# Attention rebuilt inside an encoder layer: loads in place of swap matmuls, the query's root inside the exponential, values stationary, probabilities divided on GpSimd

## What was changed

Each sequence's k is loaded straight into both halves of the partitions, and a second time, as q is, with the halves of every head swapped, so the swap matmuls and the copies of k go; loads go by sequence. The gains of q_norm and k_norm are folded into the tables of cosine and sine. Means of squares are taken with the squares as the stationary operand and tokens on partitions; the root of q becomes the scale of the exponential, the root of k is spread by transposes and multiplied in. GpSimd multiplies the probabilities by the reciprocal of their sum before they are transposed; the transposes of a group's four heads share a bank, and the values are the stationary operand, so the product comes out transposed and the transposes behind it go. Scores run two groups ahead in place of one, with three score buffers. The diff, cut to its core:

```diff
@@ -1038,70 +1034,111 @@
...
+                def raw(s):
+                    for half in range(2):
+                        sp.dma_start(core.k_both[half * HD:(half + 1) * HD, :, by_sequence(s)],
+                                     k_rows[:, :, by_sequence(s)]).then_inc(k_in[s], 16)
+                    sp.dma_start(core.qk[:, :, by_sequence(s)], q_rows[:, :, by_sequence(s)]).then_inc(q_in[s], 16)
+
+                def swapped(s):
+                    for at in range(0, P, HALF):
+                        sp.dma_start(k_sw[at:at + HALF, :, by_sequence(s)],
+                                     k_rows[(at % HD) ^ HALF:((at % HD) ^ HALF) + HALF, :, by_sequence(s)])\
+                            .then_inc(k_sw_in[s], 16)
+                    for at in range(0, P, HALF):
+                        sp.dma_start(q_sw[at:at + HALF, :, by_sequence(s)],
+                                     q_rows[at ^ HALF:(at ^ HALF) + HALF, :, by_sequence(s)])\
+                            .then_inc(q_sw_in[s], 16)
+
+                raw(0)
+                swapped(0)
+                sp.dma_start(vx, v_rows).then_inc(v_in, 16)
+                raw(1)
+                swapped(1)
 
...
-                        sp.wait_ge(x_used, NQKT - NQT)
-                        for kv in range(HKV):
-                            for half in range(2):
-                                k = k_raw[HD * (kv % 2):HD * (kv % 2) + HD, kv // 2, :]
-                                sp.dma_start(core.k_both[half * HD:(half + 1) * HD, kv, :], k).then_inc(k_copied, 16)
                     if 2 <= i < 2 + D // ZW:
                         zeros(i - 2)
...
+                def means(n):
+
+                    kind, s, first, count = SQUARES[n]
+                    pe.wait_ge(sq_ok, n + 1)
+                    at = C_HEADS - C_LATE + (2 if kind == "k" else 0)
+                    for i in range(count):
+                        column = (HQ if kind == "k" else 0) + 2 * (first + i)
+                        for j, t in enumerate(tiles_of(s)):
+                            part = square[n % 2][:, i * SEQS[s] + j * P:i * SEQS[s] + (j + 1) * P]
+                            last = pe.matmul(core.bank[4 + s][:, t * MW + column:t * MW + column + 2], part,
+                                             core.late[:, at:at + 2], start=True, stop=True)
+                    last.then_inc(mean_mm, 1)
+
+                def spread_roots(r):
+
+                    pe.wait_ge(rk_ok, r + 1)
+                    for t in (2 * r, 2 * r + 1):
+                        for kv in range(HKV):
+                            last = pe.transpose(core.bank[RK_BANK[t]][:, kv * P:(kv + 1) * P], spread[:, t % 2, kv, :],
+                                                core.ident)
+                        last.then_inc(rk_mm, 1)
+
...
+                def turned(g, b):
+                    n = BLOCK0[g] + b
+                    if n >= 2:
+                        pe.wait_ge(t_free, n - 1)
+                    for c in range(QPK):
+                        at = (c % 2) * 2 * P + (c // 2) * P
+                        last = pe.transpose(core.bank[4 + n % 2][:, at:at + P],
+                                            score[g % NS3][:, c, b * P:(b + 1) * P], core.ident)
+                    last.then_inc(t_mm, 1)
+
+                def values(g):
+                    t, kv = GROUPS[g]
                     lo, n = window(t)
-                    pe.wait_ge(t_free, ORDER["probs", t, kv, m] + 1)
-                    if head % 8 == 0 and t >= 1:
-                        pe.wait_ge(o_ok, 2 * t - 1 + head // 8)
-                    at = (head % 8) * HD
+                    if g:
+                        pe.wait_ge(o_ok, g)
+                    else:
+                        pe.wait_ge(left, 2 * OPEN_PIECES - 1)
                     for b in range(n):
-                        last = pe.matmul(core.bank[4 + head // 8][:, at:at + HD],
-                                         pT[m % 4][:, b * P:(b + 1) * P],
-                                         core.v[:, lo + b, kv * HD:(kv + 1) * HD], start=(b == 0), stop=(b == n - 1))
+                        pe.wait_ge(t_free, BLOCK0[g] + b + 1)
+                        for half in range(2):
+                            last = pe.matmul(core.bank[PV_BANK][half * HD:(half + 1) * HD, 0:2 * P],
+                                             core.v[:, lo + b, kv * HD:(kv + 1) * HD],
+                                             pT[(BLOCK0[g] + b) % NPT][:, half * 2 * P:(half + 1) * 2 * P],
+                                             start=(b == 0), stop=(b == n - 1))
                     last.then_inc(pv_mm, 1)
...
+                for u in range(6):
...
+                for n in range(FIRST_MEANS):
+                    means(n)
...
+                unit(6)
+                for n in range(FIRST_MEANS, len(SQUARES)):
+                    means(n)
...
+                for r in range(NT // 2):
+                    spread_roots(r)
+                    if r < 2:
+                        unit(7 + r)
+                pe.wait_ge(k_ok, 4)
                 scores(0)
-                for r, (kind, t, j, m) in enumerate(PLAN):
-                    if kind == "probs":
-                        if m % QPK == 0:
-                            more = m // QPK + 1 < len(GROUPS)
-                            if more:
-                                scores(m // QPK + 1, range(2))
-                            for u in UNITS_AT[m // QPK]:
-                                unit(u)
-                            if more:
-                                scores(m // QPK + 1, range(2, QPK))
-                        if r >= 2:
-                            pe.wait_ge(t_free, r - 1)
-                        pe.wait_ge(p_ok, m + 1)
-                        for b in range(window(t)[1]):
-                            last = pe.transpose(core.bank[2 + r % 2][:, b * P:(b + 1) * P],
-                                                score[(m // QPK) % 2][:, m % QPK, b * P:(b + 1) * P], core.ident)
-                        last.then_inc(t_mm, 1)
-                        if m >= 2:
-                            values(m - 2)
-                    else:
-                        if t == NT - 1 and j == 0:
-                            values(NT * HQ - 2)
-                            values(NT * HQ - 1)
-                        pe.wait_ge(t_free, r - 1)
-                        pe.wait_ge(o_ok, 2 * t + j + 1)
-                        for c in range(4):
-                            last = pe.transpose(core.bank[2 + r % 2][:, c * P:(c + 1) * P],
-                                                o[t % 2][:, (4 * j + c) * P:(4 * j + c + 1) * P], core.ident)
-                        last.then_inc(t_mm, 1)
+                scores(1)
+                pe.wait_ge(k_ok, NT)
+                for g, (t, kv) in enumerate(GROUPS):
+                    pe.wait_ge(norm_ok, g + 1)
+                    for b in range(2):
+                        turned(g, b)
+                    if g + 2 < NGR:
+                        scores(g + 2)
+                    for b in range(2, window(t)[1]):
+                        turned(g, b)
+                    for u in UNITS_AT[g]:
+                        unit(u)
+                    values(g)
...
+                        act.activation(p, p, ACT.Exp, bias=neg[:, t, h + c:h + c + 1], scale=q_scale[:, t, h + c:h + c + 1],
...
+                for g, (t, kv) in enumerate(GROUPS):
+                    for n in range(BLOCK0[g], BLOCK0[g + 1]):
+                        act.wait_ge(t_mm, n + 1)
+                        if n >= NPT:
+                            act.wait_ge(pv_mm, GROUP_OF[n - NPT] + 1)
+                        act.activation(pT[n % NPT], core.bank[4 + n % 2][:, :], ACT.Copy).then_inc(t_free, 1)
+                    if g + 2 < NGR:
+                        probabilities(g + 2)
+                    for u in UNITS_AT[g]:
+                        leave(u)
...
+                def sine(j):
+                    x = q_sw[:, 2 * j:2 * j + 2, by_sequence(1)]
+                    pool.tensor_tensor(x, x, over(core.sin, 2, 1), ALU.mult).then_inc(sin_ok, 1)
+
+                def normed(g):
+                    t, kv = GROUPS[g]
+                    pool.wait_ge(den_ok, g + 1)
+                    width = window(t)[1] * P
+                    p = score[g % NS3][:, :, 0:width]
+                    pool.tensor_tensor(p, p, den[:, t, QPK * kv:QPK * (kv + 1)].unsqueeze(2).to_broadcast([P, QPK, width]),
+                                       ALU.mult).then_inc(norm_ok, 1)
+
                 clear_passed(core, pool)
-                for i in range(NQKT):
-                    cosine(i)
-                for i in range(2, ATT_SIDES):
-                    lower_piece(pool, core, ATT_PIECE + RING + i)
+                pool.wait_ge(tables_ok, 1)
+                cosine("k", 0, 0, HKV, 1)
+                lower_piece(pool, core, ATT_PIECE + RING)
+                cosine("q", 0, 0, NQT, FIRST_MEANS)
```

(163 more changed lines are left out.)

240 lines of the change are left out of this document (78 added, 162 removed).

## The computation

```python
q = apply_rope(rmsnorm(q, q_norm), cos, sin)      # 16 heads of 64
k = apply_rope(rmsnorm(k, k_norm), cos, sin)      # 4 heads of 64
sc = einsum('bqkgd,bskd->bkgqs', qb, kb) * HEAD_DIM ** -0.5   # blocks of 128, keys within +-128
sc = where(valid, sc, NEG_INF)
m = maximum(max(sc, -1), sink)
p = exp(sc - m)
p = p / (sum(p, -1) + exp(sink - m))
attn = einsum('bkgqs,bskd->bqkgd', p, vb)
...
x = x + (sigmoid(gate_a) * (attn @ w_out_attn) + sigmoid(gate_s) * (ssm @ w_out_ssm)) @ w_o
x = x + hier_moe(rmsnorm(x), ...)                 # 32 experts, top 2
```

## Baseline

| | us |
|---|---|
| median of 3 executions (lowest, highest) | 2015.57 (2014.43, 2025.21) |
| span of the profiled execution | 2017.1 |
| TensorE busy over the span | 1821.3 (90%) |
| VectorE, ScalarE, GpSimd busy | 1305.0, 1020.7, 658.3 |
| first unit of the attention stage on TensorE | starts at 757.49 |
| first instruction behind the attention stage | starts at 1022.66 |

### Its profile

The page is one execution under the profiler, slowest core; times in us unless marked ns, Lnnn a source line. Parts: engine busy times, 40 slices in busy tenths (PEclk is TensorE's granted clock), DMA queues, the critical chain, the costliest instruction groups (busy, mean ns, idle before and its releaser), DMA issues. The chain is left out here.

```text
span 2017.1 us, 26318 instructions
## 1 busy us (share of the span) xinstructions
PE 1821.3 (90%) x9522; PEld 1439.4 (71%) x9522; DVE 1305.0 (65%) x1359; ACT 1020.7 (51%) x1593; POOL 658.3 (33%) x374
## 2 busy tenths in 40 slices
PE   4898998999999989899999899894999999999993
PEld 3777876887778765577778788773677777777772
DVE  2676865884886671734345446415888888888885
ACT  4243533443354343156676421323577777778771
POOL 5247637555664871300034431310000111001100
PEclk7999999999999998899989999886999999999997
DMA  3242433435335343311146453334899999999995
GB/s 112 67 129 75 128 110 92 125 102 146 103 107 139 114 137 143 99 51 58 61 152 194 149 188 110 122 126 176 302 354 370 373 375 372 374 370 374 370 375 202
DMA packets 228111, 379.52 MB, mean 188 GB/s; under 512 B 14576, under 2 KB 176624, under 8 KB 203312
## 3 DMA queue, kind: packets, MB, share of 16 engines
q1 hardware_dynamic: 220272, 363.45, 52.5%
q0 software_dynamic: 7168, 12.60, 1.8%
q10 hardware_dynamic: 576, 2.18, 0.3%
HBM read 333.94 MB, written 55.25 MB: 193 GB/s over the span
## 5 line engine op out<-in xcount | busy, mean ns | idle before, releaser
L2067 DVE TENSOR_TENSOR e_w_low<-e_raw,e_w_high 128x2048 fp32r<-128x2048 f32 x190 | 426.5, 2285 | 62.1 <-ACT e_w_high L2063 62.1
L523 POOL TENSOR_TENSOR w_w_low<-w_raw,w_w_high 128x1024 fp32r<-128x1024 f32 x92 | 251.3, 2733 | 451.6 <-ACT w_w_high L518 451.6
L185 PE MATMUL bank<-h_high,w_w_high 128*128 128x256 f32 x960 | 338.3, 352 | 32.0 <-ACT ssd_conv_in L802 16.8
L2063 ACT ACTIVATE e_w_high<-e_raw 128x2048 fp32r<-128x2048 f32 x190 | 349.7, 1914 | 0.0
L185 PE MATMUL bank<-h_low,w_w_high 128*128 128x256 f32 x960 | 328.5, 342 | 0.0
L185 PE MATMUL bank<-h_high,w_w_low 128*128 128x256 f32 x960 | 328.0, 342 | 0.0
L185 PEld LDWEIGHTS bank<-h_high,w_w_high 128*128 128x128 f32 x960 | 187.8, 196 | 66.5 <-issue 30.7
L2079 PE MATMUL bank<-e_w_high,e_xT_high 128*96 128x512 f32 x512 | 207.0, 404 | 3.2 <-DVE e_xT_low L2160 1.6
L2079 PE MATMUL bank<-e_w_high,e_xT_low 128*96 128x512 f32 x512 | 203.5, 397 | 0.0
L946 DVE SCALAR_TENSOR_TENSOR ssd_xc<-ssd_conv_in,ssd_conv_p,ssd_xc 128x774 f32<-128x774 f32 x144 | 196.2, 1362 | 10.8
L2079 PE MATMUL bank<-e_w_low,e_xT_high 128*96 128x512 f32 x512 | 202.6, 396 | 0.0
(11 more groups left out here) (296 smaller groups left out, 3609.6 us busy)
## 6 DMA issues: line engine op xcount, KB each, us to landing
e_raw<-in_w_gate SPq DMA_DIRECT2D x64, 1024.0 KB, 7.4
e_raw<-in_w_up SPq DMA_DIRECT2D x64, 1024.0 KB, 7.7
e_raw<-in_w_down SPq DMA_DIRECT2D x64, 1024.0 KB, 6.8
w_raw<-in_w_in SPq DMA_DIRECT2D x68, 512.0 KB, 3.9
ssd_decays<-decay_sums SPq DMA_DIRECT2D x48, 512.0 KB, 6.4
projected<-ssd_side SPq DMA_DIRECT2D x36, 384.0 KB, 2.5
w_raw<-in_w_out_ssm SPq DMA_DIRECT2D x16, 512.0 KB, 4.2
y_ssd<-ssd_y SPq DMA_DIRECT2D x24, 256.0 KB, 2.4
```

Of the source, the lines that this page charges most:

```text
L185: last = pe.matmul(out, lhs[k][a], rhs[k][b], start=(k == 0 and m == 0), stop=(k == n - 1 and m == 2))
L523: pool.tensor_tensor(self.pair[u].low[:, :, :], self.raw[u][:, :, :], self.pair[u].high[:, :, :].bitcast(F32), ALU.subtract).then_inc(self ...
L2063: act.activation(pair[n].high[:, :], core.raw[c][:, :], ACT.Copy).then_inc(high_ok, 1)
L2067: dve.tensor_tensor(pair[n].low[:, :], core.raw[c][:, :], pair[n].high[:, :].bitcast(F32), ALU.subtract).then_inc(low_ok, 1)
```

## Timing with the edit

Change in run time: -1.4%.

The changed kernel takes 1989.85 us (median of 4 executions, 1985.76 to 1992.9) against 2017.55 us for the kernel before (4 executions, 2014.43 to 2025.21): a ratio of 0.9856, 95% interval 0.9831 to 0.9880, or 27.7 us less. The profiled execution took 1990.16 us, its span is 1988.3 us.

The account below looks back on a forecast made before the run. The prediction took the changing stage to be bound by TensorE and the waits that feed it. Gains of 30 us in the opening and 6 us in the groups sum to 36 us, 2015.6 to 1980 us, range 1955 to 2002.

Parts of the forecast that it names:

- the stage lies on the path to the end: Attention stage: bound by TensorE and its feeding waits; the next stage starts when it ends, so savings shorten the kernel.
- The opening: Before the first transposes of probabilities: the rotation's matmuls and copies go, replacements come in; a gain of 30 us.
- the 27 us: Opening: estimate for late means, spreading k's root (24 transposes), a longer way into the first group, and side units.
- the rotation: Kernel before, first rotation matmul (793.54 us) to first transposes of probabilities (850.61 us): 57 us, about 9 us side units.
- The product with the values: Groups: 448 short records, 61.2 us of TensorE, become 224 of 256 columns at 0.21 us, 48 us; no great saving.
- The groups: The 24 groups after the opening: 6 to 15 us saved, part going into waits; counted as a gain of 6 us.
- the chain of a group: Groups, scores to transposes with GpSimd's multiply: some 11 to 13 us; two groups ahead hide about 13.
- The strongest way to a slower end: Groups: VectorE and GpSimd slow each other, link 18 us or more, group 9 us or more; about 50 us lost, 2030 us.

## Looking back

### Why the prediction was right on the outcome, and where its terms were off

The kernel was forecast at 1980 us (1955 to 2002) and measured 1989.85; the gain was forecast at 36 us and is 27.7. The main cause of the measured gain is the opening of the attention stage: with the matmuls that spread the root and swapped the halves gone, TensorE has 22.3 us less to do there (84.18 to 61.87) and the opening takes 69.95 us instead of 93.12. This is read from the traces of the two kernels; no run brought one of the parts back, so how much each gave is not shown. The 24 groups behind it gave only 5.0 us (172.05 to 167.06), although TensorE lost 23.6 us of work there (162.72 to 139.17), since VectorE and ScalarE now take turns: in the groups VectorE's sums waited 37.5 us for exponentials, and ScalarE's exponentials 57.9 us for VectorE.

- That the stage lies on the path to the end, and that its saving reaches the end, held: it lost 28.2 us in the two profiles (265.17 to 237.01), the kernel 27.7.
- The opening was sized at 30 us and gave 23.2. The term that was mis-sized is the 27 us put down for everything that comes in place of the rotation; on the same reckoning (the 36.05 us ahead of the rotation in the kernel before, taken from 69.95 in all now) it took 33.9. Behind the early units, which take 4.1 us less than before, pass 38.0 us: the late means of squares, 96 records with 128x128 weights and two columns each, from 787.67 to 805.87 us, 18.2 us, most of it at a granted clock of 0.50 to 0.51; then 10.9 us for the spread of the root and two side units; then 8.9 us from the first scores to the first transposes (816.74 to 825.65).
- The product with the values was called no great saving: 224 records of 256 columns at 0.21 us, about 48 us for 61.2. It took 30.8. The two halves write to different 64 columns of TensorE and run side by side; sent through the same 64 columns they took 55.1 us.
- The groups were sized at 6 us and gave 5.0, but by two errors that cancel: TensorE's saving was larger than thought, and the loss to waits was larger and of another kind. The forecast looked at the chain of a group from its scores over maxima, exponentials, sum and GpSimd's division to its transposes, put it at 11 to 13 us, and held scores two groups ahead to hide it but for small waits. For one three-block group it is 10.9 us (scores at 910.36, transposes at 921.29), and from transposes to transposes two groups on pass 11.95 us (909.34 to 921.29), less than two periods of 6.84: the chain fits. What sets the period is the order on VectorE: the sum of one group, which waits for its exponentials, stands ahead of the next group's maxima, which the next exponentials wait for. With the maxima put first, and their scores issued earlier to allow it, the groups took 148.23 us instead of 167.06 and the kernel 1974.8 us, with the division no shorter.
- The other part of that turn is what GpSimd does meanwhile, its divisions above all. While one runs, small VectorE instructions that take 0.16 us alone are held up, to 0.65 and 0.73 us in the mean. With only one key of each head divided, which leaves the other probabilities undivided, in the order of the change the groups took 150.97 us and the kernel 1975.0; with maxima and scores put first as well 136.90 us and 1954.9. So the order, almost without the division, is worth 14.1 us of the groups, of which some 3.9 us are small instructions that were held up less.
- The strongest way to a slower end, VectorE and GpSimd slowing each other until a group lasts 9 us, was right in kind and far too large: a group lasted 7.0 us in the mean (167.06 over 24), where the forecast's own way to a loss needed 9. (By its own terms that way ends nearer 2034 than 2030 us: 48 us lost, 30 gained.)
- That the length of the chain over GpSimd's division sets the pace is not borne out: it would hold VectorE back at the scores, and VectorE waited for scores 6.0 us in all. With the division moved to VectorE, where it is shorter (1.23 us instead of 1.90 for two blocks) but stands in VectorE's own turn, the kernel took 1995.9 us, 6.0 more. How much of the 16 us won by dividing one key is the hold-up and how much the shorter chain was not isolated; the small instructions got shorter by 18.5 us, which is enough to explain it. The attempt to avoid the hold-up alone, with single-column instructions, made the turn longer by 3.8 us and the kernel 6.1 us slower.

### What to carry to other kernels

In a pipeline of maxima, exponentials and sums, ask of each engine's fixed order whether an instruction that waits for the other engine stands ahead of one that the other engine waits for; here three score buffers, and scores two groups ahead, did not keep two engines from taking turns. Take the next group's maxima before the last group's sum. Work moved to GpSimd can lengthen VectorE's smallest instructions severalfold (from 0.16 to 0.65 and 0.73 us here), and they count when ScalarE waits for them; and when TensorE's busy time falls more than the stretch, look for such a cycle before cutting more of TensorE's work.

### What the runs showed of the hardware

A 128x4 VectorE instruction with two operands in SBUF waited here for a running GpSimd multiply to its end. In the changed kernel, VectorE's timeline has:

```profile
836.37 2.18 DVE L1460 TENSOR_TENSOR att_top<-att_top,row 128x4 f32<-128x4 f32 x1
```

And GpSimd's, of the same kernel:

```profile
836.17 2.36 POOL L1378 TENSOR_TENSOR mergedT<-mergedT,late 128x1024 f32<-128x1024 f32 x1
```

Both end at 838.5 us, and where L1458 and L1460 start beside a GpSimd multiply elsewhere in the groups, they end within 0.14 us of its end, as at 914.4 us. The maxima, with one operand in PSUM, took their 0.55 us beside GpSimd's division all the same. The section "Who interferes with whom" of the Trainium skill's page "SBUF — State Buffer" says that a VectorE instruction with two SBUF inputs contends with a GpSimd instruction that reads SBUF, and that one with at most one SBUF input outside the two-port modes does not; the trace agrees, and the 96 single-column instructions of the experiment, at 267 ns in the mean and none over 275, agree as well. The negation L1462 on 128x4, with one SBUF operand, was held up in that experiment (466 ns in the mean, 170 when free); whether it ran in a two-port mode, no run shows.

TensorE's clock fell while it was busy. The changed kernel by stretches around the late means:

```profile
787.70:792.00 4.30, 3.60 (x34) 3.51 (x32) 4.30 (x1) 1.05 (x2) 4.30 (x1) 1.00 1.06 199
792.00:798.00 6.00, 5.95 (x28) 5.95 (x29) 5.91 (x4) 2.01 (x3) 6.00 (x4) 0.51 1.07 207
798.00:806.00 8.00, 8.00 (x39) 8.00 (x40) 2.06 (x2) 2.21 (x4) 6.48 (x2) 0.50 1.08 269
```

From 792 to 806 us the granted clock was 0.50 to 0.51, the 1.2 GHz level, with TensorE recorded as busy; it had been at 1.00, the 2.4 GHz level, from 787.70 to 792.00 us. What it did from 787.67 us on, ahead of the fall and after it, were matmuls that move two columns past 128x128 weights. 64 of their records took 13.82 us there, 216 ns each; the first 48 records of the same kind took 7.06 us, 147 ns each, under a granted clock of 0.74. Whether wider matmuls would have kept the clock was not tried.
